# Two-layer hybrid model: modulation weights in whole k blocks, their rows through device memory

## The edit

A modulation slab is now one k block of 128 rows over 2048 columns (two pieces), so that a row of it is 8 KB in one stretch, and a group j of four covers k blocks 2j and 2j+1. Its four quarters of the partitions are then four column blocks, not partial sums; VectorE adds each group to an accumulator that holds the bias row (`take_mod`), the row is stored to device memory, and is loaded back to all partitions. The row sums are gone. Layer 0 makes group 0 (pieces 0, 1) at its start and groups 1 and 2 in the levels, one group at each (level, t); layer 1's twelve groups are made in layer 0's dense feed-forward, where the ring has two slots more. The first gate product comes before the transposes of y. The narrow weights, the convolution taps and a bias, formerly seven loads and 17 transposes a layer, are packed on the host into one array. The small loads of layer 1 and its gain move into the feed-forward.

```diff
-def mod_group(s, l, piece, hf):
-    s.group([("ada", l, k, piece * D + hf * W512) for k in range(2)], [("mod", l, piece, hf)])
-def mod_groups(s, l, pieces):
...
+def mod_group(s, l, group, j, *where):
+    s.group([("ada", l, 2 * j + i, group) for i in range(2)], [where + ("mod", l, group, j)])
 def schedule():
...
     for l in range(DEPTH):
-        mod_groups(s, l, (0, 1))
-        s.add(("cols", l))
+        if l == 0:
+            for j in range(4):
+                mod_group(s, l, 0, j)
...
             for t in range(NT):
                 s.add(("X", l, lev, t))
+                if l == 0:
+                    mod_group(s, l, 1 + (lev - 1) // 2, 2 * ((lev - 1) % 2) + t)
...
-                    if lev < 5:
-                        mod_group(s, l, *LEVEL_MODS[lev - 1])
...
-        mod_groups(s, l, (2, 5))
-        s.add(*[("yT", l, g, t) for g in range(2) for t in range(NT)])
         for g in range(3):
             for hf in range(2):
+                i = 2 * g + hf
                 s.group([("mg", l, g, k, hf) for k in range(2)], [("mg", l, g, hf, t) for t in range(NT)])
+                if i == 0:
+                    s.add(*[("yT", l, y, t) for y in range(2) for t in range(NT)])
...
                     s.group([("w1", k, f) for k in range(2)], [("ffn", l, "w1", f, t) for t in range(NT)],
                             (4, widths[f]))
+                    mod_group(s, l + 1, *divmod(2 * f, 4), "ffn")
...
                     s.group([("w3", k, f) for k in range(2)], [("ffn", l, "w3", f, t) for t in range(NT)],
                             (4, widths[f]))
+                    mod_group(s, l + 1, *divmod(2 * f + 1, 4), "ffn")
+def place_slabs(slabs):
+    dense = [n for n, (key, _, _) in enumerate(slabs) if key[0] in ("w1", "w2", "w3")]
+    wide = range(dense[0], dense[-1] + 1)
+    free = list(range(RING))
+    extras = list(range(RING, RING + EXTRA))
+    slot, uses, before, last = [], [], [], {}
+    for n in range(len(slabs)):
+        if n == wide.start + RING:
+            free = extras + free
+        if n == wide.stop:
+            free = [i for i in free if i < RING]
+        i = free.pop(0)
+        free.append(i)
+        slot.append(i)
+        before.append(last.get(i))
+        uses.append(sum(1 for j in slot if j == i))
+        last[i] = n
+    return slot, uses, before
...
+                if kind == "ada":
+                    _, l, k, group = key
+                    return w_ada[l][k * P:(k + 1) * P, group * 2 * D:(group + 1) * 2 * D]
...
-            def mod_products(l, piece, hf):
-                o = begin(("mod", l, piece, hf))
+            def mod_products(l, group, j, *where):
+                o = begin(where + ("mod", l, group, j))
                 for si in range(2):
                     n = ns[0]
                     ns[0] += 1
...
-                    for kk in range(4):
-                        ins = mm(o[32 * kk:32 * kk + 32, :],
-                                 cactf[:, 4 * si + kk:4 * si + kk + 1].broadcast_to([P, 32]), ring[:, n % RING, kk, :],
-                                 si == 0, si == 1)
+                    k = 2 * j + si
+                    for i in range(4):
+                        ins = mm(o[32 * i:32 * i + 32, :], cactf[:, k:k + 1].broadcast_to([P, 32]),
+                                 mslot(SLOT[n])[:, i, :], si == 0, si == 1)
...
-            def mod_rows(l, piece, hf):
-                parts[0] += 1
-                pe.wait_ge(S("part_ready"), parts[0])
-                o = begin(("modr", l, piece, hf))
-                end(mm(o[:], sum32[:], part[:, (parts[0] - 1) % 2, :], True, True))
...
+            def mod_source(l, piece):
+                act.wait_ge(S(f"mods_stored{3 * l + piece // 2}"), 16)
+                return mods[6 * l + piece:6 * l + piece + 1, :]
+            def bias_row(g):
+                if g >= 2:
+                    act.wait_ge(S(f"mods_stored{g - 2}"), 16)
+                l, group = divmod(g, 3)
+                load(f"bias_row{g}", mod_acc(g)[0:P:32, :],
+                     b_ada[l, group * 2 * D:(group + 1) * 2 * D].rearrange("(i n) -> i n", n=W512))
+            def store_row(g):
+                act.wait_ge(S("mod_row_ready"), g + 1)
+                load(f"mods_stored{g}", mods[2 * g:2 * g + 2, :].rearrange("a (i n) -> (a i) n", n=W512),
+                     mod_acc(g)[0:P:32, :])
+                if g == 0:
+                    bias_row(2)
+            def row_loads(l):
+                for s in range(2):
+                    load("rows_landed", mod[:, s, :], mod_source(l, s).broadcast_to([P, D]))
...
+                small(packed[:], pack[l])
...
+                        if f == 3:
+                            small_loads(1)
+                        if f == 4:
+                            load("rows_landed", grow[1], g_mix[1:2, :].broadcast_to([P, D]))
+                            row_loads(1)
+                            bias_row(5)
...
+            def take_mod(l, group, j, *where):
+                key = where + ("mod", l, group, j)
+                g = 3 * l + group
+                b = job(key)
+                if j == 0:
+                    v.wait_ge(S(f"bias_row{g}"), 16)
+                chain(tt(mod_acc(g), mod_acc(g), b[:], ALU.add))
+                fr(key)
+                if j == 3:
+                    v.sem_inc(S("mod_row_ready"), 1)
```

More of the change, by code:

```diff
@@ L31 @@
 RING = 4
+EXTRA = 2
 SPLITS = 3
@@ L208, in low_makers @@
     return out, {"low_pool": made}, w
-SMALLS = 19 * 16
+SMALLS = 10 * 16
 LEVELS = 6
-LEVEL_MODS = [(3, 0), (3, 1), (4, 0), (4, 1)]
 BESIDE = [("qkC", QC), ("vB", VB), ("vC", VC), ("zA", ZA)]
@@ L260, in hybrid_kernel @@
                   conv_b, b_i, b_f, norm_b, w_gla2, b_gla, norm_c, w_br, w_mg, b_mg, w_o,
[L261 removed]
+                  w1_d, w3_d, w2_d, w_router, b_router, w1_e, w3_e, w2_e, pack, out):
     with ExitStack() as ctx:
@@ L294, in hybrid_kernel @@
         cactf = sb("cactf", [P, KD])
[L295 to L298, removed]
+        packed = sb("packed", [P, KD * 40 + 66])
+        wsm = packed[:, 0:KD * 40].rearrange("p (k n) -> p k n", n=40)
+        cols = packed[:, KD * 40:KD * 40 + 66]
         wsm2 = sb("wsm2", [P, 2, KD, 40], F32R)
@@ L368, in hybrid_kernel, with mod_acc @@
         gTs = small_T[0:16, :]
-        grow = LB.rearrange("p t n -> p (t n)")
+        grow = [LB.rearrange("p t n -> p (t n)"), late[:, 3 * D:4 * D]]
+        def mod_acc(g):
+            return late[:, g % 2 * W512:(g % 2 + 1) * W512]
+        mods = nc.dram_tensor("mod_rows", (6 * DEPTH, D), F32, kind="Internal").ap()
         bmg = [b.rearrange("p t n -> p (t n)") for b in (XB, Dm, DT)]
@@ L442, in hybrid_kernel @@
         NW = len(weights)
+        SLOT, USES, BEFORE = place_slabs(plan.slabs)
         JOB = {k: i for i, k in enumerate(order)}
@@ L494, in source @@
                 kind = key[0]
-                if kind in ("ada", "in"):
+                if kind == "ada":
+                    _, l, k, group = key
+                    return w_ada[l][k * P:(k + 1) * P, group * 2 * D:(group + 1) * 2 * D]
+                if kind == "in":
                     _, l, k, col = key
-                    w = (w_ada if kind == "ada" else w_in)[l]
-                    return w[k * 512:(k + 1) * 512, col:col + W512]
+                    return w_in[l][k * 512:(k + 1) * 512, col:col + W512]
                 if kind == "mg":
@@ L516, in _ @@
                     sp.dma_start(xs[:], x[0].rearrange("(t p) d -> p t d", p=P)).then_inc(S("x_landed"), 16)
[L517 to L521, removed]
+                if BEFORE[n] is not None:
+                    sp.wait_ge(S(lows_by[BEFORE[n]][0]), lows_by[BEFORE[n]][1])
+                elif SLOT[n] >= RING:
+                    sp.wait_ge(S("h_ready"), 2 * NT)
+                src = source(key)
+                src = src.rearrange("p (k n) -> p k n", n=W512) if key[0] == "ada" else src.rearrange("(k p) n -> p k n", p=P)
+                sp.dma_start(mslot(SLOT[n])[:, 0:kt, 0:width], src).then_inc(S(f"slab{SLOT[n]}"), 16)
             def experts(blk):
@@ L570, in _ @@
             chain(pool.memset(st[:], 0.0))
+            chain(pool.memset(late[:, 0:2 * W512], 0.0))
             pool.memset(cst[:, 4:8], 0.0).then_inc(S("consts_ready"), 1)
@@ L622, in _ @@
                 w = wsplit[:, (highs[n] - 1) % SPLITS, :, 0:kt, 0:width]
-                pool.tensor_tensor(w[:, 1], ring[:, n % RING, 0:kt, 0:width], w[:, 0].bitcast(F32), ALU.subtract) \
+                pool.tensor_tensor(w[:, 1], mslot(SLOT[n])[:, 0:kt, 0:width], w[:, 0].bitcast(F32), ALU.subtract) \
                     .then_inc(S("low_pool"), 1)
@@ L749, in mod_products @@
                     ns[0] += 1
-                    pe.wait_ge(S(f"slab{n % RING}"), 16 * (n // RING + 1))
-                    for kk in range(4):
-                        ins = mm(o[32 * kk:32 * kk + 32, :],
-                                 cactf[:, 4 * si + kk:4 * si + kk + 1].broadcast_to([P, 32]), ring[:, n % RING, kk, :],
```

(130 more changed lines are left out.)

17 lines of the change are left out of this document (removed).

## The computation

```python
def reference(x, c, w_ada, b_ada, g_mix, g_ffn, g_final, w_in, ...):   # x (1, 256, 1024), c (1, 1024), all float32
    c_act = jax.nn.silu(c)
    for layer in range(2):
        mod = c_act @ w_ada[layer] + b_ada[layer]          # w_ada[layer] (1024, 6144): 25 MB
        sh1, sc1, gt1, sh2, sc2, gt2 = jnp.split(mod, 6, axis=-1)
        h = _rms(x, g_mix[layer]) * (1 + sc1) + sh1
        x = x + gt1 * _token_mixers(h, w_in[layer], ...)   # delta rule, mLSTM and GLA branches, merged by gates
        h = _rms(x, g_ffn[layer]) * (1 + sc2) + sh2
        f = _swiglu(h, w1_d, w3_d, w2_d) if layer == 0 else _moe(h, ...)   # dense 1024x2816; 8 experts, top 2
        x = x + gt2 * f
    return _rms(x, g_final)
```

## Where the time went without the edit

| | |
|---|---|
| three runs | 2173.68, 2178.07, 2181.68 us |
| profiled execution | 2175.69 us, span 2173.9 us |
| TensorE busy | 1957.3 us (90%) |
| VectorE, ScalarE, GpSimd busy | 1394.8, 1140.8, 565.1 us |
| start of layer 0 (to the first transposes of h) | 0 to about 60 us |
| levels of layer 0 | about 156 to 246 us |
| zC to the first gate product of layer 0 | 300.78 to 339.90 us |
| row statistics before the second norm of layer 0 | 474.38 to 478.92 us |
| dense feed-forward of layer 0 | about 485 to 685 us |
| experts of layer 1 | from about 1150 us |

### One profiled run, no edit

One profiled execution on the slowest core, in us unless ns is written; L12 is line 12 of the kernel. 1 busy time (PEld: TensorE's weight loads), 2 busy tenths in 40 slices (PEclk: granted clock), 3 DMA queues, 4 the chain that ended last, 5 costly groups with the idle time before them and its releaser, 6 DMA issues.

```text
span 2173.9 us, 25372 instructions
## 1 busy us (share of the span) xinstructions
PE 1957.3 (90%) x10023; PEld 1598.1 (74%) x10023; DVE 1394.8 (64%) x1304; ACT 1140.8 (52%) x991; POOL 565.1 (26%) x200
## 2 busy tenths in 40 slices
PE   3899879969996699988987999999999999999993
PEld 0788767848884598775865888888888888888882
DVE  1567572550001466764446888888888888888884
ACT  2352214434431353314426777777777777777773
POOL 4345208847872353405850000000000000000000
PEclk8899989989998799999997999999999999999997
DMA  8335427534547434508635999999999999999991
GB/s 278 113 131 183 147 98 280 191 110 157 192 156 245 126 130 142 207 20 291 202 126 196 372 373 371 362 381 372 376 350 365 382 366 372 361 383 372 378 365 69
DMA packets 153046, 548.37 MB, mean 252 GB/s; under 512 B 18588, under 2 KB 21448, under 8 KB 109912
## 3 DMA queue, kind: packets, MB, share of 16 engines
q1 hardware_dynamic: 137136, 527.47, 65.9%
q10 hardware_dynamic: 15208, 17.11, 2.5%
q0 software_dynamic: 576, 2.10, 0.3%
HBM read 541.39 MB, written 5.24 MB: 251 GB/s over the span
## 4 chain that ended last, share of the span: by engine, by line
PE 79%; DVE 10%; ACTq 3%; ACT 2%; issue 2%; DMA 2%; POOL 1%; DVEq 0%; POOLq 0%
PE bank L671 77%; DVE work L1580 4%; ACTq L1216 2%; PE bank L675 2%; POOL wsplit L623 1%; DVE work L1675 1%; DMA brt<-in_b_router_dram 1%; ACT wsplit L1177 1%; DVE work L1590 0%; DMA ring<-in_w_mg_dram 0%; DVE xs L1580 0%; DVE hT L1580 0%; DVE mod L1584 0%; DVE st L1952 0%; DVE work L1673 0%
## 5 line engine op out<-in xcount | busy, mean ns | idle before, releaser
L671 PE MATMUL bank<-wsplit,hT 128*128 128x512 f32 (+1 forms) x3648 | 847.9, 389 | 4.2 <-DVEq L1627 2.1
L671 PEld LDWEIGHTS bank<-wsplit,hT 128*128 128x128 f32 x3648 | 674.4, 188 | 148.6 <-issue 5.0
L623 POOL TENSOR_TENSOR wsplit<-ring,wsplit 128x2048 fp32r<-128x2048 f32 (+1 forms) x120 | 545.5, 4564 | 563.5 <-ACT wsplit L1177 563.4
L671 PE MATMUL bank<-wsplit,act 128*128 128x512 f32 x2088 | 496.3, 395 | 8.7 <-DVEq L1627 6.6
L2129 DVE TENSOR_TENSOR wsplit<-ring,wsplit 128x2048 fp32r<-128x2048 f32 x192 | 439.7, 2292 | 78.1 <-ACT wsplit L1481 77.8
L671 PEld LDWEIGHTS bank<-wsplit,act 128*128 128x128 f32 x2088 | 393.1, 189 | 98.3 <-DVEq L1627 7.4
L1481 ACT ACTIVATE wsplit<-ring 128x2048 fp32r<-128x2048 f32 x192 | 368.2, 1919 | 137.2 <-PE bank L671 137.0
L2129 DVE TENSOR_TENSOR wsplit<-work,wsplit 128x2048 fp32r<-128x2048 f32 x144 | 329.4, 2291 | 49.4 <-ACT wsplit L1481 49.4
L1177 ACT ACTIVATE wsplit<-ring 128x2048 fp32r<-128x2048 f32 (+1 forms) x120 | 223.5, 1871 | 256.2 <-PE bank L671 159.9
L1481 ACT ACTIVATE wsplit<-work 128x2048 fp32r<-128x2048 f32 x144 | 276.2, 1919 | 104.3 <-PE bank L671 104.3
L636 POOL DMA_INDIRECT work<-expert_rows,row_no x4 | 4.1, 1034 | 994.9 <-issue 994.9
(11 more groups left out here) (247 smaller groups left out, 1089.4 us busy)
## 6 DMA issues: line engine op xcount, KB each, us to landing
ring<-in_w_e_dram SPq DMA_DIRECT2D x192, 1024.0 KB, 6.8
work<-in_w_e_dram SPq DMA_DIRECT2D x144, 1024.0 KB, 6.8
ring<-in_w_ada_dram SPq DMA_DIRECT2D x48, 1024.0 KB, 7.3
ring<-in_w_in_dram SPq DMA_DIRECT2D x40, 1024.0 KB, 6.8
ring<-in_w_d_dram SPq DMA_DIRECT2D x30, 1024.0 KB, 5.1
ring<-in_w_mg_dram SPq DMA_DIRECT2D x24, 1024.0 KB, 5.2
ring<-in_w_br_dram SPq DMA_DIRECT2D x12, 1024.0 KB, 5.1
ring<-in_w_o_dram SPq DMA_DIRECT2D x8, 1024.0 KB, 5.1
```

Of the source, the lines that this page charges most:

```text
L623: pool.tensor_tensor(w[:, 1], ring[:, n % RING, 0:kt, 0:width], w[:, 0].bitcast(F32), ALU.subtract) \
L671: return pe.matmul(o, a, b, start=start, stop=stop, skip_group_check=True, **kw)
```

## Expected

Bounds in turn: small-row loads and modulation products at each layer's start, TensorE in levels and dense feed-forward, a drained pipeline before the merge. Terms -38 - 8 - 40 + 12 + 27 - 9 = -56 us gave 2122 us, between 2102 and 2144.

## Timing with the edit

The edit saved 1.4% of the run time.

The changed kernel takes 2144.82 us (median; 2143.21 to 2146.39) beside 2179.88 us of the kernel before on the same chip. The ratio is 0.9856, 95% interval 0.9835 to 0.9878. That is faster by 1.4%, but by 35 us and not by 56, and 0.8 us above the range. The experiments were run later, on two chips; each has a ratio to the kernel before on its own chip, and runs are compared by these ratios.

A forecast was written before the change was run, and what follows sets the result against it.

The forecast's parts named there:

- Stage before the merge: Before the merge in both layers: first gate product fills TensorE's 8.88 us hole, its split made ahead; -20 us each, -40.
- Layer 1's start: From layer 1's first small load to the normalisation, 42.4 us: rows ready early, only 4.5 us of statistics stay; -38 us.
- Layer 0's start: Start of layer 0: one packed read replaces scattered small loads, but a store and load through device memory follow; -8 us.
- Levels of layer 0: Layer 0's level phase: four more modulation groups less four row sums, +4 us, and stalls of the four-slab ring, +8.
- Dense feed-forward: Layer 0's dense feed-forward, TensorE full: takes layer 1's 12 modulation groups, +23 us, and waits, +4.
- Layer 1 from its first transposes to the last projection: Layer 1's levels: lose four modulation groups and four row sums, about 12 us, of which -9 is counted.
- The strongest rival: Four-slab ring starves the levels by 35 us and the feed-forward by another 30, giving 2190 us; slower had chance 0.01.

## Looking back

### Why the prediction was wrong

The forecast was 2122 us (2102 to 2144); the kernel takes 2144.8. The direction held. Of the six terms of the forecast three came within 2 us, two were off by 6 and by 10 us, and one, the stage before the merge, was put at -40 us for both layers and measured -6.5.

- **Stage before the merge: the step that failed.** The forecast said that the first gate product would fill the hole of 8.88 us in which TensorE waits for VectorE, and that the split of its weights would be made ahead, for -20 us a layer. It left VectorE's work on y as long as it was: for the split that now runs beside it, it counted nothing. From the start of the last projection to the second gate product layer 0 went from 52.0 us (300.78 to 352.78) to 49.1 (296.66 to 345.80), and layer 1 from 52.6 to 49.0. The gate product did fill the hole. But the low half of its split is work of GpSimd, which reads SBUF, and it moved onto the time in which VectorE normalises and gates y, the outputs of the branches, with operations whose operands both lie in SBUF. These eleven operations grew from 11.2 to 28.0 us, and the transposes of y and the branch product behind them wait for y. In the kernel before, that time was free by the order of its work: modulation slabs need no split, so GpSimd was idle there.
- **That this is the main cause** is shown from both sides. With the low parts of the first four slabs of the merge cut to 16 columns of 512, the work on y took 11.2 us again, the stage 33.0 and 33.1 us, which is 19.0 and 19.5 us less than before where 20 were forecast, and the kernel 2119.2 us, ratio to before 0.9745 instead of 0.9856: 1.1%, 24 us (an upper bound, since TensorE's short waits for those parts went as well). With four unused subtractions of GpSimd added beside the work on y in the kernel before, this took 24.4 us and the kernel 26.1 us more. With seven memsets there instead, 12.98 us of writes without reads, the work on y took 11.2 us and the kernel 2175.63 us beside 2176.49. The Trainium skill, SBUF — State Buffer, section Who interferes with whom, says that a VectorE instruction with two SBUF inputs contends with a GpSimd instruction that reads SBUF, and not with one that only writes it. By that rule the work on y must wait beside the subtractions and not beside the memsets; the runs agree (24.4 us and 11.2 us).
- **A smaller part is TensorE's clock.** While TensorE stood idle behind y its granted clock fell from 1.00 to 0.50 (1.2 GHz), and it was back at 1.00 only in the middle of the first branch product: the transposes of y took 3.9 us and that product 7.83, where with the low parts cut short, at 1.00, they took 1.91 and 5.78. That is 4 us of the stage in layer 0, and it follows from the wait for y.
- **Layer 1's start**, put at -38 us: from the last feed-forward product to the first transposes of h it fell from 51.5 us (678.41 to 729.95) to 19.4 us (695.68 to 715.11), -32. The modulation rows were ready, as forecast. What was left between the residual's last addition and the normalisation, the statistics, took 7.0 us (705.46 to 712.46) and not 4.5, and one addition of the residual, xs<-xs,work, took 4.16 us instead of 0.69 while GpSimd made a split: the same clash once more, here read from the trace alone.
- **Layer 0's start**, put at -8: the first transposes moved from 59.73 to 53.35, -6.4. The round trip through device memory runs from the store at 31.95 to the gain at 44.57, 12.6 us.
- **Levels of layer 0**, put at +12: up to the last projection the changed kernel's lead over the kernel before fell from 6.4 to 4.1 us, +2.3. The stalls of 8 us that the forecast counted did not come: 286 GB/s passed from 180 to 200 us, and the longest wait of TensorE for a low part in the levels was 0.69 us.
- **Dense feed-forward**, put at +27: it grew from 190.1 us (488.31 to 678.41) to 216.0 (479.66 to 695.68), +25.9. Twelve groups of 1.92 us (the forecast took 1.95) are 23.0 of these, on a TensorE that was full.
- **Layer 1 from its first transposes to the last projection**, put at -9: -8.0. The lead first shrank, in part since a mask product in SBUF took 4.25 us instead of 0.69 beside a split of 4.50 us, and then grew in the levels.

The stages sum to -6.4 + 2.3 - 6.5 + 25.9 - 32.1 - 8.0 = -24.8 us. The stretches that the forecast left out brought another -5.4, which makes the 30.2 us between the spans of the two profiled executions (2173.9 and 2143.7; the medians lie 35 us apart). The merge missed its term by 33.5 us and the start of layer 1 by 6; the levels, 10 us cheaper than feared, and the stretches left out covered a part of this by luck.

The strongest rival, a starved ring with a time of 2190 us, did not happen: 288 GB/s passed in the feed-forward with TensorE busy in all 200 us from 485 to 685. Its own sum was a little high: 35 and 30 us on top of the forecast make 2187.

### What to carry to other kernels

Before moving work into a hole of one engine, ask what the moved work sets off on the other engines: here the hole of TensorE was filled, and the split that feeds it took the SBUF reads that the critical engine needed. If GpSimd's reads and a chain of VectorE operations with two SBUF operands both lie in front of the same product, serve the chain first: with GpSimd waiting until y was done, and y transposed before the gate product, the changed kernel gained about 10 us with no work removed. And when an added load gives nearly the forecast time, look in the timeline whether it ran where it was meant to: subtractions placed behind GpSimd's wait for a gate slab gave 2211 us where 2212 were forecast, but ran after the work on y and held back TensorE instead.

### What the runs showed of the hardware

- VectorE's tensor_tensor with both operands in SBUF waits beside GpSimd's 128x2048 subtractions, about one operation for one subtraction and whatever its size: 128x1024 takes 1.23 us alone and 5.5 us beside them, 128x512 takes 0.69 alone and 4.8 to 4.9. Beside four unused subtractions in the kernel before, 128x1024 took 4.5 us. GpSimd is slower too: these four took 17.22 us beside the work on y, and 14.63 us where VectorE only ran operations with one operand in a bank.
- With one operand in a bank of PSUM there is no such wait: work<-bank,work and act<-bank,act of 128x512 kept 0.69 us beside running subtractions.
- GpSimd's memsets of 128x2048 (1.85 us each) did not lengthen any of the eleven operations on y.
- Transfers did not lengthen them either: they took 11.2 us while 298 GB/s came in, and 28.0 us while 162 GB/s did.
- The first branch product after the wait for y took 7.83 us for 24 matmuls at a mean granted clock of 0.72; the later ones took 5.66. Here the hole cost more than its own length.
